# Gated recurrence scores: one predicated copy over four neighbouring PSUM banks, groups alternating over eight

### What is the reference?

```python
def gla_mixer(q, k, v, a_lr, r, w_up, b_up, norm_g):
...
    def step(state, inp):
        qc, kc, vc, gc = inp
        bcum = jnp.cumsum(gc, axis=2)
        o_inter = jnp.einsum('bhck,bhkv->bhcv', qc * jnp.exp(bcum), state)
        diff = bcum[:, :, :, None, :] - bcum[:, :, None, :, :]
        decay = jnp.exp(jnp.where(causal[None, None, :, :, None], diff, -jnp.inf))
        attn = jnp.einsum('bhik,bhjk,bhijk->bhij', qc, kc, decay)
        o_intra = jnp.einsum('bhij,bhjv->bhiv', attn, vc)
        blast = bcum[:, :, -1:, :]
        state = jnp.exp(blast[:, :, 0, :])[..., None] * state + jnp.einsum(
            'bhjk,bhjv->bhkv', kc * jnp.exp(blast - bcum), vc)
        return state, o_inter + o_intra
...
```

### What was edited?

The score tiles of the four heads now lie in four neighbouring banks, and a group is one tile and one half of the levels for all heads: sixteen matmuls, the heads innermost, so that neighbouring matmuls use different row groups and different banks. Groups alternate between banks 0 to 3 and 4 to 7, so TensorE may run two of these larger groups ahead. All four banks of a group are reported filled in its last four matmuls. One predicated copy takes a level of all four heads (4 x 128 columns, the mask broadcast over the heads), and one plain copy takes the cross scores of all heads. The arithmetic and the number of matmuls stay the same. PSUM is declared as one tensor of eight banks.

```diff
@@ -127,11 +127,11 @@
 
 
 
-N_CROSS = TT * 2 * GH
+N_LEVEL = TT * 2
 LAYER_USES = (
     [(6 + g % 2, f"hT{g}") for g in range(4)] + [(6, "small")]
     + [(4, "z0"), (5, "z1"), (7, "aT"), (6, "gpre"), (7, "gqkT"), (4, "z2"), (5, "z3"), (4, "z4"), (5, "z5")]
-    + [(n % 4, f"gs{n}") for n in range(N_CROSS + GH)]
+    + [(4 * (n % 2) + h, f"gs{n}_{h}") for n in range(N_LEVEL + 1) for h in range(GH)]
     + [(4, "z6"), (5, "z7"), (6, "sgu"), (4, "z8"), (7, "gla"), (5, "z9"), (6, "qT0"), (7, "qT1"), (6, "kT"), (7, "cT")]
     + [(b, f"sc{u}_{b}") for u in range(4) for b in range(3)]
     + [(4, "cmpk"), (5, "cmpv")]
@@ -210,7 +210,8 @@
             pass
         with nc.sbuf_tensor("expert_r", [P, EXPERT_R], F32R) as expert_r:
             pass
-        bank = [ctx.enter_context(nc.psum_tensor(f"bank{b}", [P, 512], F32)) for b in range(8)]
+        banks = ctx.enter_context(nc.psum_tensor("banks", [P, 8, 512], F32))
+        bank = [banks[:, b, :] for b in range(8)]
 
         def const(name):
             at, n = CC[name]
@@ -736,26 +737,24 @@
                 rows_piece(l, P_Q0, "z5")
 
                 pe.wait_ge(once("decayed_ready"), l + 1)
-                for n in range(N_CROSS):
-
-                    t, lg, h = n // 8, n // 4 % 2, n % 4
-                    rows = slice(DK * h, DK * h + DK)
-                    out = wait_empty(pe, l, f"gs{n}")
-                    for j in range(4):
-                        lev = 4 * lg + j
-                        if lev < len(LEVELS):
-                            o = (lev + 1) * SEQ + t * P
-                            k_, q_ = E[rows, o:o + P], QE[rows, o:o + P]
-                        else:
-                            k_, q_ = gk[rows, t * P:(t + 1) * P], gq[rows, t * P:(t + 1) * P]
-                        ins = pe.matmul(out[:, j * P:(j + 1) * P], k_, q_, start=True, stop=True)
-                    fill(l, f"gs{n}", ins)
-                for h in range(GH):
-
-                    rows = slice(DK * h, DK * h + DK)
-                    out = wait_empty(pe, l, f"gs{N_CROSS + h}")
-                    fill(l, f"gs{N_CROSS + h}",
-                         pe.matmul(out[:, 0:P], E[rows, 0:P], QE[rows, P:SEQ], start=True, stop=True))
+                for n in range(N_LEVEL + 1):
+
+                    t, lg = n // 2, n % 2
+                    outs = [wait_empty(pe, l, f"gs{n}_{h}") for h in range(GH)]
+                    for j in range(4 if n < N_LEVEL else 1):
+                        for h in range(GH):
+                            rows = slice(DK * h, DK * h + DK)
+                            lev = 4 * lg + j
+                            if n == N_LEVEL:
+                                k_, q_ = E[rows, 0:P], QE[rows, P:SEQ]
+                            elif lev < len(LEVELS):
+                                o = (lev + 1) * SEQ + t * P
+                                k_, q_ = E[rows, o:o + P], QE[rows, o:o + P]
+                            else:
+                                k_, q_ = gk[rows, t * P:(t + 1) * P], gq[rows, t * P:(t + 1) * P]
+                            ins = pe.matmul(outs[h][:, j * P:(j + 1) * P], k_, q_, start=True, stop=True)
+                            if j == 3 or n == N_LEVEL:
+                                fill(l, f"gs{n}_{h}", ins)
                 rows_piece(l, P_Q1, "z6")
                 rows_piece(l, P_SLC, "z7")
 
@@ -1703,25 +1702,25 @@
                 dve.wait_ge(once("decayed_ready"), l + 1)
                 evac_z(l, 5, "z5")
                 then(dve.memset(AT[:, 0:2, :], 0.0))
-                for n in range(N_CROSS):
-                    t, lg, h = n // 8, n // 4 % 2, n % 4
-                    src = wait_filled(dve, l, f"gs{n}")
-
-                    then(dve.memset(wait_carrier, 0.0))
-                    for j in range(4):
-                        lev = 4 * lg + j
-                        ins = dve.copy_predicated(AT[:, t, h * P:(h + 1) * P], masks[:, lev * P:(lev + 1) * P],
-                                                  src[:, j * P:(j + 1) * P])
-                        if j < 3:
-                            then(ins)
-                    empty(l, f"gs{n}", ins)
-                    wait_emptied(dve, l, f"gs{n}")
-                for h in range(GH):
-                    src = wait_filled(dve, l, f"gs{N_CROSS + h}")
-                    empty(l, f"gs{N_CROSS + h}", dve.tensor_copy(AT[:, 2, h * P:(h + 1) * P], src[:, 0:P]))
-                    wait_emptied(dve, l, f"gs{N_CROSS + h}")
-                for h in range(GH):
-                    wait_emptied(dve, l, f"gs{N_CROSS + h}")
+                for n in range(N_LEVEL + 1):
+                    t, lg, b0 = n // 2, n % 2, 4 * (n % 2)
+                    for h in range(GH):
+                        wait_filled(dve, l, f"gs{n}_{h}")
+                    if n == N_LEVEL:
+                        ins = dve.tensor_copy(AT[:, 2, :].rearrange("p (h j) -> p h j", h=GH), banks[:, 0:GH, 0:P])
+                    else:
+                        then(dve.memset(wait_carrier, 0.0))
+                        for j in range(4):
+                            lev = 4 * lg + j
+                            ins = dve.copy_predicated(AT[:, t, :].rearrange("p (h j) -> p h j", h=GH),
+                                                      bc(masks[:, lev * P:(lev + 1) * P], 1, GH),
+                                                      banks[:, b0:b0 + GH, j * P:(j + 1) * P])
+                            if j < 3:
+                                then(ins)
+                    empty(l, f"gs{n}_0", ins)
+                    wait_emptied(dve, l, f"gs{n}_0")
+                    for h in range(1, GH):
+                        dve.sem_inc(bank_emptied[b0 + h], 1)
                 dve.sem_inc(once("gla_scores_ready"), 1)
                 low(l, 7)
 
```

### What did one profiled run look like?

How to read it: one execution, slowest core, us unless ns; L and a number is a source line. 1 busy time by engine, 2 the same in 40 slices (tenths; PEclk the granted TensorE clock), 3 DMA queues, 4 the chain that set the end, 5 groups by cost and what they waited for, 6 DMA issues and landing times.

```text
span 2088.4 us, 29144 instructions
## 1 busy us (share of the span) xinstructions
PE 1837.9 (88%) x10816; PEld 1633.0 (78%) x10816; DVE 1350.4 (65%) x1573; ACT 1051.2 (50%) x1029; POOL 0.2 (0%) x4
## 2 busy tenths in 40 slices
PE   4986799978968899959998898579999999999995
PEld 4886689978856899949887798557888888888874
DVE  3885454445875454445443436578888888888885
ACT  2435243334153343333333433257888787888883
POOL 0000000000000000000000000000000000000000
PEclk9787899998776899979988699779999999999997
DMA  5222135551221255534321043338888888888882
GB/s 208 79 101 101 61 136 186 182 194 66 80 101 41 81 201 181 181 128 164 119 101 61 21 141 122 116 121 332 329 318 328 321 326 320 326 331 318 327 330 93
DMA packets 53564, 379.79 MB, mean 182 GB/s; under 512 B 6081, under 2 KB 6257, under 8 KB 8177
## 3 DMA queue, kind: packets, MB, share of 16 engines
q1 hardware_dynamic: 52096, 374.78, 48.3%
q10 hardware_dynamic: 1392, 3.97, 0.6%
HBM read 377.68 MB, written 1.05 MB: 181 GB/s over the span
## 4 chain that ended last, share of the span: by engine, by line
PE 53%; DVE 7%; ACT 6%; issue 6%; DVEq 0%; ACTq 0%
PE bank L568 14%; PE bank L570 13%; PE bank L569 13%; PE bank L1039 4%; ACT w_hi L1383 3%; DVE expert_r L2272 2%; PE bank L635 2%; PE bank L661 2%; PE bank L647 1%; PE bank L1056 1%; DVE arena L1451 1%; ACT arena L1132 1%; PE bank L619 1%; ACT nat L1105 1%; ACT w_hi L1094 1%
## 5 line engine op out<-in xcount | busy, mean ns | idle before, releaser
L1451 DVE TENSOR_TENSOR w_lo<-raw,w_hi 128x2048 fp32r<-128x2048 f32 x301 | 687.8, 2291 | 275.5 <-ACT w_hi L1094 224.5
L1094 ACT ACTIVATE w_hi<-raw 128x2048 fp32r<-128x2048 f32 x146 | 278.8, 1911 | 432.1 <-PE bank L570 412.3
L568 PE MATMUL bank<-w_hi,xT_hi 128*128 128x256 f32 (+2 forms) x1104 | 353.1, 320 | 6.2 <-ACT xT_hi L1393 2.8
L570 PE MATMUL bank<-w_lo,xT_hi 128*128 128x256 f32 (+2 forms) x1104 | 348.3, 316 | 0.0
L569 PE MATMUL bank<-w_hi,xT_lo 128*128 128x256 f32 (+2 forms) x1088 | 341.5, 314 | 0.0
L1383 ACT ACTIVATE w_hi<-raw 128x2048 fp32r<-128x2048 f32 x155 | 297.3, 1919 | 83.3 <-PE bank L570 81.6
L568 PE MATMUL bank<-xT_hi,w_hi 128*128 128x256 f32 x968 | 280.3, 290 | 0.9 <-DVE xT_lo L1451 0.8
L569 PE MATMUL bank<-xT_hi,w_lo 128*128 128x256 f32 x968 | 277.5, 287 | 0.0
L570 PE MATMUL bank<-xT_lo,w_hi 128*128 128x256 f32 x968 | 277.3, 286 | 0.0
L568 PEld LDWEIGHTS bank<-w_hi,xT_hi 128*128 128x128 f32 x1104 | 216.3, 196 | 20.2 <-DVE xT_lo L1451 3.4
L570 PEld LDWEIGHTS bank<-w_lo,xT_hi 128*128 128x128 f32 x1104 | 215.6, 195 | 11.5
(11 more groups left out here) (279 smaller groups left out, 2496.2 us busy)
## 6 DMA issues: line engine op xcount, KB each, us to landing
raw<-in_stream SPq DMA_DIRECT2D x301, 1024.0 KB, 4.8
xT<-in_stream SPq DMA_DIRECT2D x52, 1024.0 KB, 4.8
lc<-in_lc ACTq DMA_DIRECT2D x3, 570.5 KB, 3.5
cc<-in_cc SPq DMA_DIRECT2D x1, 1249.0 KB, 9.0
x<-in_x SPq DMA_DIRECT2D x1, 1024.0 KB, 4.9
out<-nat SPq DMA_DIRECT2D x1, 1024.0 KB, 4.8
lrow<-in_lrow ACTq DMA_DIRECT2D x3, 288.0 KB, 4.0
arena<-in_masks SPq DMA_DIRECT2D x1, 512.0 KB, 13.1
```

The lines of the kernel that those rows point to most:

```text
L568: pe.matmul(out, stat[0], mov[0], start=first, stop=False)
L570: return pe.matmul(out, stat[0], mov[1], start=False, stop=last)
L1094: act.activation(w_hi[:, s, :], raw[:, s, :], ACT.Copy).then_inc(hi_ready, 1)
L1451: return dve.tensor_tensor(out, a_, b_, op)
```

### How fast was the old version?

| Quantity | Value |
|---|---|
| Median of 3 runs | 2088.61 us (2084.78 to 2089.62) |
| Profiled execution | 2090.16 us, span 2088.4 us |
| Busy share of the span | TensorE 88%, VectorE 65%, ScalarE 50% |
| Mean granted TensorE clock | 0.902 |
| First layer: first score matmul, first predicated copy | 77.91, 80.04 us |
| First layer: last predicated copy ends, next weight piece on VectorE starts | 103.80, 105.47 us |
| All predicated copies | 128, each 299 ns (median) |

### What was predicted before the run?

It took TensorE at half clock to become the score stage's limit, with VectorE's cadence as the faster alternative; weighed to 9.5 us a layer, 19 us in all, this gave 2069.5 us, range 2059 to 2079.

### Faster or slower?

New time over old: 0.994, so faster.

The changed kernel took 2074.95 us (median of 4 runs, 2071.56 to 2075.95) against 2086.7 us (median of 4, 2084.55 to 2089.62): a ratio of 0.994, interval 0.992 to 0.9959, about 12 us less. The profiled execution took 2073.98 us with a span of 2072.2 us. Busy VectorE time fell from 1350.4 to 1332.5 us, the mean granted TensorE clock is 0.905 against 0.902.

What follows compares the result with a forecast made beforehand.

Steps and rivals of the forecast that it cites:

- The forecast saving of VectorE: Score stage: a group of four heads takes 3.0 us instead of 5.8, 11.4 us less on VectorE in a layer.
- The first group was also to start 1 us later: Score stage: VectorE's first group starts about 1 us later, since it needs sixteen matmuls, 32 records, 2.81 us.
- TensorE as the new limit: Score stage at clock 0.50: sixteen matmuls take 5.4 us, more than VectorE's 3.0; next piece starts about 8.3 us earlier.
- the forecast's faster case: Score stage: if matmuls overlap more or the clock stays up, VectorE's 3.0 us cadence rules; next piece starts 13 us earlier.
- 9.5 us a layer: Score stage: weighed saving between 8.3 us (TensorE limits) and 13 us (VectorE limits), 19 us in all.
- That the whole gain reaches the end: Behind the score stages: evacuations and ScalarE work wait for TensorE and move with it, keeping 19 us in all.
- The feared slowdown: Score matmuls: alternating row groups and banks destroys pipelining, 0.79 us each, 64 take 50 us, about 2136 us; slower 0.04.

### Why the prediction came out in its range, by a sum that was wrong in four terms

The forecast was 2069.5 us, 19 us less than before, in a range of 2059 to 2079; the kernel took 2074.95 us, 12 us less than the 2086.7 us measured beside it. Timed once more, it took 2075.38 us against 2089.41 us, 14 us less. The stage below is the work from the first score matmul to the start of the next projection piece (z6) on TensorE, and a group is the sixteen score matmuls that one hand-over to VectorE covers, in four PSUM banks. Half clock is a granted clock of 0.50, and the lead is by how much the changed kernel is ahead of the one before at the same instruction.

- **Cause of the outcome.** The kernel is faster because VectorE's merging of the score matrices no longer waits for itself. Before, 64 predicated copies of 128 columns in a layer formed one chain, each waiting for the one before, 0.325 us apiece. With sixteen narrow copies in a group left in place, and a wait only between levels, sixteen copies took 3.67 us and the kernel 2077.59 us, 0.9931 of before. With the twelve other waits of each group put back they took 5.30 us, and the kernel 2090.05 us, 1.0007 of before, although TensorE ran as fast as in the changed kernel and had all eight banks. One wide copy for four heads takes those waits away, and 0.67 us a group besides (3.00 against 3.67 us). In the stage that is 26.67 us before, 25.61 with narrow copies that each wait, 19.07 with the waits only between levels, and 16.40 with wide copies. The rest of the change is needed too: with all groups in four banks the kernel took 0.9965 of before, with the matmuls in the old order 0.9973.
- **The forecast saving of VectorE: right in direction, sized by the wrong part.** It read the gain as fewer fixed costs of narrow copies and put a group at 3.0 us instead of 5.8. A group takes 3.72 us: the four copies 3.00 instead of 2.8, since one lasts 724 ns and the next starts 0.75 us after it, and 0.63 us idle behind them where the old kernel had 0.06 to 0.15 in front of each memset. For four heads the hand-overs with their memsets so cost 0.72 us after and 0.64 before (5.84 less 5.20 of copies); the forecast left 0.2. In the trace that idle time holds the wait for the group's last copy and three increments of semaphores in VectorE's queue, which release TensorE; what each takes was not measured apart. The saving was 8.5 us in the four groups of a layer, not 11.4. The first group was also to start 1 us later; its first copy came 2.0 us behind the first score matmul, against 2.1 before, so that term was nothing.
- **TensorE as the new limit: wrong.** The forecast took 0.34 us a score matmul at half clock, 5.4 us for sixteen, from matmuls that follow each other on the same row group of the array (the 32 rows of one head) and in the same bank. With the heads innermost, neighbours use different row groups and banks, and sixteen matmuls (32 records) took 2.09 us at half clock; TensorE waited 3.4 and 1.6 us for VectorE in front of the two later groups. With the heads outermost again, 64 records took 5.00 us instead of 2.07, VectorE's last two groups came 5.05 us apart at half clock, close to the forecast's 5.4, with 1.95 us of waiting for TensorE, and the stage took 18.6 us. So the price was about right for the old order, and the forecast carried it over to the new one. Whether the row groups or the banks make the overlap was not separated. The Trainium skill, TensorEngine Tiling (Array Packing), Key Properties, states: "Different tiles can execute LdWeights and Matmul in parallel". These two runs agree with it, 2.07 against 5.00 us for 64 records.
- **A wait that was left out.** The forecast let the next projection piece start right behind the cross scores, at 96.3 us with TensorE as the limit and at 91.6 with VectorE as the limit. But that piece is written to bank 4, which the scores used to leave alone. In the changed kernel the last group holds banks 4 to 7, so TensorE waited 2.70 us more, until VectorE's last predicated copy ended (94.09 us, the piece starts at 94.22). Without this wait it would have been free at 91.5, which is what the forecast's faster case says.
- **The stage: nearly right.** The forecast took 9.5 us a layer, weighed between 8.3 with TensorE as the limit and 13 with VectorE as the limit. The stage went from 26.67 to 16.40 us, 10.3 less. VectorE too cheap and the wait left out on one side, TensorE too dear and a later start that didn't come on the other offset each other: that the sum came so near was luck. The second set of banks mattered more than the overlap: with all groups in four banks the stage took 23.7 us, since the engines took turns. These effects don't add up, since each is measured with the others in place.
- **That the whole gain reaches the end: wrong, and the largest miss of the total.** Everything behind the stage did move with TensorE, until the value matmuls of the sparse attention about 110 us later. There the kernel before had 6.9 us at full clock between two stretches at half (58 records); the changed kernel ran it all at half clock (35 records in 8 us), and 10.8 us of lead became 6.2 in the first layer and 17.6 became 13.0 in the second. 20.5 us gained, 9.3 given back. That it goes with the clock and not with a dependency is shown by the profiles of the changed kernel and of its variants, with stages 1 to 10 us shorter than before: in the four passes (of fourteen) where the clock came back in between as it did before, the lead changed by 0.1 us at most; in the ten others 4.4 to 6.7 us were lost. No run set the clock by itself. A kernel with one copy too many in each group, its stage 3.0 us longer, took 2075.4 us like the changed one. Why the clock comes back in one pass and not in the next, with the same work in front, is not settled; the same program did both in its two layers.
- **What is left over.** The profiled spans differ by 16.2 us, 5.0 more than 20.5 less 9.3. Most of it is two steps of 1.7 us where the program is the same in both kernels (the lead grows from 6.2 to 7.8 us at 455 to 464 us, and from 13.0 to 14.7 at 902 to 911). Both lie at half-clock stretches that are 3.4 us longer before (3.4 + 23.9 us before, 23.9 after; 3.4 + 20.5 before, 20.5 after). The rest comes in pieces under 1 us, 0.4 ahead of the first stage among them. The kernel before, timed beside the experiments, spread from 2079.68 to 2096.91 us. Single steps of this size are not put down to the change.
- **The feared slowdown did not come.** The forecast's worst case let alternating row groups and banks destroy the pipelining, 0.79 us a matmul and 2136 us. The alternation does the opposite.

### What carries over to other kernels?

Look at whether equal instructions on one engine wait for each other before asking how wide they are: of a group's 5.8 us, dropping waits that the data did not need gave 1.4, and quadrupling the width 0.7 more. Put small matmuls on different row groups and in different banks next to each other, and give the reader a second set of banks, or the two engines take turns. When a stage takes more banks, look at which bank the work behind it writes: here that piece waited 2.7 us for the last copy. And where the granted clock moves between its levels, a gain in one stage has to be followed to the end: compare the same instruction of both traces at many places, since a stage 110 us later gave back nearly half.

### What did the runs show of the hardware beyond that?

Independent predicated copies on VectorE overlap: each record lasts 293 ns, yet sixteen run in 3.67 us, one every 0.23 us, with a wait only after every fourth; with a semaphore wait after each they come every 0.33 us (5.30 us for sixteen). Twelve more waits cost 1.63 us, 0.14 us each. The Trainium skill, VectorE: DVE Perf Modes, The DRAIN you can't avoid, states for its eight tensor copies that a semaphore after each costs nothing extra. For these copies from PSUM it differs by those 0.14 us a wait, and the measurement decides.

A predicated copy took 299 ns for 128 columns of one bank and 724 ns for 512 columns over four banks with the mask repeated over the heads, 1.1 ns for each further column. A plain copy of 512 columns took 0.69 us from four banks as from one.

Score matmuls with 32 rows, heads innermost, came every 32 ns a record at full clock (64 in 2.07 us) and every 65 ns at half (32 in 2.09 us), against 78 ns (64 in 5.00 us at full clock) in the old order.
